# The up-projection of a squared-ReLU feed-forward layer by seven half-sum products instead of eight

## The diff under test

The up products of a pair are taken as a 2x2 block product: two units (rows of blocks) by two halves of K, times two halves of K by two token groups of 350. Seven products of half K and one group, of sums and differences of the blocks, replace the eight (Strassen's form):

- p1 = (A11+A22)(B11+B22), p2 = (A21+A22)B11, p3 = A11(B12-B22), p4 = A22(B21-B11), p5 = (A11+A12)B22, p6 = (A21-A11)(B11+B12), p7 = (A12-A22)(B21+B22)
- C11 = p1+p4-p5+p7, C12 = p3+p5, C21 = p2+p4, C22 = p1-p2+p3+p6

A is the weights of one pair, B the gained activations. p3 is added onto p5 in PSUM, p7 onto p1 and p2 onto p4, after ScalarE has copied the first of the two out; GpSimd forms the rest of C22 in SBUF. The third token group (348 columns) is computed as before, in `ga` and `gb`. A pair is thus 7 x 4 x 3 + 2 x 8 x 3 = 132 matmuls in place of 144, over 16 pairs. The sums of the weights (five a pair, 128 x 512) are made on GpSimd and then split by ScalarE and VectorE; the sums of the activations are made and split once, before and during the first pair. `W` is loaded for the next pair when both slots are split and the five sums are split. All 16 up pairs come first, with code written out for each pair; each squared tile (1,048 columns) is stored to DRAM, and for the down pairs the tiles come back by chunks of eight and are split then. The down products are as before, all 16 pairs one after another.

```diff
+        fu_pe = Steps(sem("fu_pe"), ["ga", "p5", "p1", "p3", "p4", "p7", "p2", "p6", "gb"])
+        fu_act = Steps(sem("fu_act"), ["e5", "e1", "c12", "e4", "c21", "sqa", "sqb"])
+        fu_dve = Steps(sem("fu_dve"), ["ga", "c11", "ra", "c22", "rb", "gb"])
+        fu_pool = Steps(sem("fu_pool"), ["f1", "d", "f2", "f3"])
+        S_ORDER = ("s5", "s1", "s7", "s2", "s6")
+        us_raw, us_hi, us_lo = sem("us_raw"), sem("us_hi"), sem("us_lo")
...
+        RA = [norms[1][0][:, 0], norms[1][1]]
+        RB = [norms[1][0][:, 1], norms[2][2]]
...
+            def store_a(n):
+                sp.wait_ge(fu_act.sem, fu_act.after(n, "sqa"))
+                sp.dma_start(ff_dram[2 * n], RA[n % 2][:, 0:TS]).then_inc(ra_st[n % 2], 16)
+
+            def store_b(n):
+                sp.wait_ge(fu_act.sem, fu_act.after(n, "sqb"))
+                sp.dma_start(ff_dram[2 * n + 1], RB[n % 2][:, 0:TS]).then_inc(rb_st[n % 2], 16)
+
+            def load_ff(c, k):
+                n = (KT * c + k) // 2
+                sp.wait_ge((rb_st if k % 2 else ra_st)[n % 2], 16 * (n // 2 + 1))
+                sp.dma_start(FSC[c % 2][1][k][:, 0:TS].bitcast(F32), ff_dram[KT * c + k]).then_inc(tile_in[k], 16)
+
+            for n in range(N_UP):
+                for s in (1, 0):
+                    sp.wait_ge(w_split[s], V_FF0 + n + (PV_RW - V_BR0 + 1))
+                sp.wait_ge(us_lo, len(S_ORDER) * (n + 1))
+                for s in range(2):
+                    load_w(V_FF0 + n + 1, s, wait=False)
+                if n:
+                    store_b(n - 1)
+                if n < N_UP - 1:
+                    store_a(n)
+            for k in range(KT):
+                sp.wait_ge(fu_pe.sem, fu_pe.after(N_UP - 1, FS_FREE[k]))
+                load_ff(0, k)
+                if k == 5:
+                    store_a(N_UP - 1)
+            store_b(N_UP - 1)
+            for c in range(FF_CH):
+                for j in range(KT // 2):
+                    v = V_DN0 + KT // 2 * c + j
+                    if v + 1 < PAIRS:
+                        for s in range(2):
+                            reload(v + 1, s)
+                    if c + 1 < FF_CH:
+                        if j == 0 and c == 0:
+                            sp.wait_ge(fu_dve.sem, fu_dve.after(N_UP - 1, "gb"))
+                            sp.wait_ge(fu_pe.sem, fu_pe.after(N_UP - 1, "gb"))
+                        if j == 0 and c:
+                            sp.wait_ge(unit_done, 2 * (V_DN0 + KT // 2 * c))
+                        for k in (2 * j, 2 * j + 1):
+                            load_ff(c + 1, k)
...
+            def product(n, name, weights, bank, more=False):
+                for k in range(KH):
+                    if n == 0:
+                        t_wait("t" + name[1], k)
+                    for wh, xh in ((0, 0), (0, 1), (1, 0)):
+                        last = pe.matmul(PS[:, bank, 0:G], weights[wh][:, k * P:(k + 1) * P],
+                                         TSUM["t" + name[1]][xh][k], start=(not more and k == 0 and wh + xh == 0),
+                                         stop=(k == KH - 1 and wh == 1), skip_group_check=True)
+                fu_pe.done(last, name)
+
+            def tail_group(n, name, weights, bank):
+                for k in range(KT):
+                    if n == 0:
+                        t_wait("g2", k)
+                    for wh, xh in ((0, 0), (0, 1), (1, 0)):
+                        last = pe.matmul(PS[:, bank, 0:TS - 2 * G], weights[wh][:, k * P:(k + 1) * P],
+                                         TEND[xh][k][:, 0:TS - 2 * G], start=(k == 0 and wh + xh == 0),
+                                         stop=(k == KT - 1 and wh == 1))
+                fu_pe.done(last, name)
+
+            def half(ws, x):
+                return [w[:, x * KH * P:(x + 1) * KH * P] for w in ws]
+
+            for n in range(N_UP):
+                pe.wait_ge(w_split[0], V_FF0 + n + (PV_RW - V_BR0 + 1))
+                if n:
+                    pe.wait_ge(fu_dve.sem, fu_dve.after(n - 1, "ga"))
+                else:
+                    pe.wait_ge(evac[0], V_FF0 - PV_FILL)
+                tail_group(n, "ga", WUP[0], 0)
+                s_wait(n, "s5")
+                if n:
+                    pe.wait_ge(fu_act.sem, fu_act.after(n - 1, "c12"))
+                product(n, "p5", SSUM["s5"], 1)
+                if n == 0:
                     pe_norm(pe, 1, (0, 1))
-                if k == 7:
+                s_wait(n, "s1")
+                if n:
+                    pe.wait_ge(fu_dve.sem, fu_dve.after(n - 1, "c11"))
+                product(n, "p1", SSUM["s1"], 2)
+                pe.wait_ge(fu_act.sem, fu_act.after(n, "e5"))
+                product(n, "p3", half(WUP[0], 0), 1, more=True)
+                if n == 0:
                     pe_norm(pe, 1, (2,))
-
-            pe_unit_split(pe, V_FF0, 0, HS, summed)
-            pe_unit_split(pe, V_FF0, 1, HS)
-
-            def pe_up(c, j):
-                pe_unit_split(pe, KT * c + j + V_FF0, 0, HS)
-                pe_unit_split(pe, KT * c + j + V_FF0, 1, HS)
-
-            def pe_down(c, pairs=KT // 2):
-                v0 = KT * c + (V_FF0 + KT // 2)
-
-                pe_unit_split(pe, v0, 0, FS, lambda k: pe.wait_ge(ff_ready, KT * c + (k + 1)))
-                pe_unit_split(pe, v0, 1, FS)
-                with pe.Fori(1, pairs) as j:
-                    pe_unit_split(pe, j + v0, 0, FS)
-                    pe_unit_split(pe, j + v0, 1, FS)
-
-            with pe.Fori(1, KT // 2) as j:
-                pe_up(0, j)
-            pe_down(0)
-            with pe.Fori(1, FF_CH - 1) as c:
-                with pe.Fori(0, KT // 2) as j:
-                    pe_up(c, j)
-                pe_down(c)
-            with pe.Fori(0, KT // 2) as j:
-                pe_up(FF_CH - 1, j)
-            pe_down(FF_CH - 1, KT // 2 - 1)
+                pe.wait_ge(w_split[1], V_FF0 + n + (PV_RW - V_BR0 + 1))
+                if n:
+                    pe.wait_ge(fu_act.sem, fu_act.after(n - 1, "c21"))
+                else:
+                    pe.wait_ge(evac[1], V_FF0 - PV_FILL)
+                product(n, "p4", half(WUP[1], 1), 3)
+                s_wait(n, "s7")
+                pe.wait_ge(fu_act.sem, fu_act.after(n, "e1"))
+                product(n, "p7", SSUM["s7"], 2, more=True)
+                s_wait(n, "s2")
+                pe.wait_ge(fu_act.sem, fu_act.after(n, "e4"))
+                product(n, "p2", SSUM["s2"], 3, more=True)
+                s_wait(n, "s6")
+                if n:
+                    pe.wait_ge(fu_dve.sem, fu_dve.after(n - 1, "c22"))
+                product(n, "p6", SSUM["s6"], 4)
+                if n:
+                    pe.wait_ge(fu_dve.sem, fu_dve.after(n - 1, "gb"))
+                tail_group(n, "gb", WUP[1], 5)
+            pe.sem_inc(unit_done, 2 * N_UP)
+
+            for c in range(FF_CH):
+                v0, x = V_DN0 + KT // 2 * c, FSC[c % 2]
+                pe_unit_split(pe, v0, 0, x, lambda k: pe.wait_ge(ff_ready, KT * c + (k + 1)))
+                pe_unit_split(pe, v0, 1, x)
+                with pe.Fori(1, KT // 2 - (c == FF_CH - 1)) as j:
+                    pe_unit_split(pe, j + v0, 0, x)
+                    pe_unit_split(pe, j + v0, 1, x)
+            FS = FSC[(FF_CH - 1) % 2]
...
+                if k >= KH:
+                    if k > KH:
+                        act.wait_ge(ut_raw, 3 * (k - KH))
+                    act.activation(g_raw.rearrange("p a b -> p (a b)"), XT[:, k - KH, 0:2 * G], ACT.Identity,
+                                   scale=par[:, V_NF + k - KH:V_NF + k - KH + 1]).then_inc(ut_g, 1)
                 act.wait_ge(evac[s], j + (V_OUT0 - PV_FILL + 1))
-                act.activation(HS[0][:, k], XT[:, k, :], ACT.Identity,
-                               scale=par[:, V_NF + k:V_NF + k + 1]).then_inc(h_hi, 1)
+                t_high("g2", k)
+                if k >= KH:
+                    t_high("t5", k - KH)
                 act_square(act, 1, k, s)
-            act_rms(act, 1)
-
-            def act_up(c):
-                with act.Fori(0, KT // 2) as j:
+                if k >= KH:
+                    for name in ("t1", "t4", "t3"):
+                        t_high(name, k - KH)
...
+            def s_high(n, name):
+                i = len(S_ORDER) * n + S_ORDER.index(name)
+                act.wait_ge(us_raw, i + 1)
+                act.wait_ge(fu_pe.sem, fu_pe.after(n - 1, "p" + name[1]) if n else 1)
+                act.copy(SSUM[name][0], s_raw[:, i % 2]).then_inc(us_hi, 1)
+
+            def a1_high(n):
+                act.wait_ge(w_in[0], 16 * (V_FF0 + n + 1))
+                act.wait_ge(fu_pe.sem, fu_pe.after(n - 1, "p3"))
+                act.copy(WUP[0][0], W[:, 0]).then_inc(w_hi[0], 1)
+
+            def a2_high(n):
+                act.wait_ge(w_in[1], 16 * (V_FF0 + n + 1))
+                if n:
+                    act.wait_ge(fu_pe.sem, fu_pe.after(n - 1, "gb"))
+                act.copy(WUP[1][0], W[:, 1]).then_inc(w_hi[1], 1)
```

(256 more changed lines are left out.)

160 lines of the change are left out of this document (116 added, 44 removed).

## What the kernel has to compute

```python
D_MODEL = 1024
D_FF = 4 * D_MODEL
def rms_norm(x, g):
    xf = x.astype(jnp.float32)
    y = xf * lax.rsqrt(jnp.mean(xf * xf, axis=-1, keepdims=True) + RMS_EPS)
    return (y * g.astype(jnp.float32)).astype(x.dtype)
...
    x = x + merged @ lw['w_out']
    h2 = rms_norm(x, lw['norm_ffn'])
    x = x + jnp.square(jax.nn.relu(h2 @ lw['w_ffn_up'])) @ lw['w_ffn_down']
```

## Baseline

| what | value |
|---|---|
| median of 3 runs | 2036.27 us (2033.21 to 2037.9) |
| the profiled execution: its own time | 2034.67 us |
| its span in the trace | 2032.8 us |
| TensorE busy, share of the span | 1960.0 us, 96% |
| VectorE / ScalarE / GpSimd busy | 987.0 us (49%) / 624.9 us (31%) / 199.1 us (10%) |
| TensorE in the stretch 1400 to 1800 us | busy 400.00 of 400.00 us, granted clock 1.00 |
| VectorE / ScalarE / GpSimd in that stretch | 103.50 / 71.29 / 0.00 us |
| DMA share and rate in that stretch | 0.14, 45 GB/s |
| the chain of waits from 1270 to 1420 us | TensorE alone, 98.9% of it unit products, 1.2% the norm's matmuls |

### One profiled run, no edit

How to read it: one execution, slowest core, us unless ns; L and a number is a source line. 1 busy time by engine, 2 the same in 40 slices (tenths; PEclk the granted TensorE clock), 3 DMA queues, 4 the chain that set the end, 5 groups by cost and what they waited for, 6 DMA issues and landing times.

```text
span 2032.8 us, 40619 instructions
## 1 busy us (share of the span) xinstructions
PE 1960.0 (96%) x16426; PEld 1819.6 (90%) x16426; DVE 987.0 (49%) x1541; ACT 624.9 (31%) x991; POOL 199.1 (10%) x177
## 2 busy tenths in 40 slices
PE   7999999999999998999999999999999999999997
PEld 7997679999999998965568999999999999999996
DVE  6556766666666666257776653331232223213334
ACT  5114433333233333245455532320122012102213
POOL 0000202222222221221110000000000000000000
PEclk9999999999999998999999999999999999999999
DMA  4212711122223326557464621111111111111112
GB/s 176 84 41 110 267 51 50 45 59 61 61 72 103 102 77 178 152 186 250 132 239 158 232 82 41 42 52 42 42 52 42 48 45 41 52 41 43 50 42 85
DMA packets 112978, 189.45 MB, mean 93 GB/s; under 512 B 62982, under 2 KB 66342, under 8 KB 111542
## 3 DMA queue, kind: packets, MB, share of 16 engines
q1 hardware_dynamic: 110550, 179.15, 27.6%
q10 hardware_dynamic: 2304, 8.50, 1.3%
HBM read 149.83 MB, written 37.79 MB: 92 GB/s over the span
## 4 chain that ended last, share of the span: by engine, by line
PE 72%; issue 14%; DVE 7%; DMA 2%; SPq 2%; ACT 2%; POOL 1%; DVEq 0%; ACTq 0%; POOLq 0%
PE ps L294 45%; PE ps L384 5%; PE ps L386 4%; PE ps L385 4%; PE ps L1036 2%; PE ps L1037 1%; PE ps L1067 1%; SPq L833 1%; DVE arena L1930 1%; DMA normed<-in_vp 1%; DVE arena L1923 1%; POOL w_fill_low L589 1%; PE ps L1224 1%; PE ps L1150 1%; PE ps L1283 1%
## 5 line engine op out<-in xcount | busy, mean ns | idle before, releaser
L294 PE MATMUL ps<-h_high,wb_split 128*128 128x350 f32 (+1 forms) x1536 | 290.6, 324 | 0.0
L294 PE MATMUL ps<-ff_high,wb_split 128*128 128x350 f32 x1488 | 280.3, 323 | 0.0
L304 ACT CAST wb_split<-weights 128x1024 fp32r<-128x1024 f32 x88 | 92.2, 1047 | 592.9 <-PE ps L294 592.9
L294 PEld LDWEIGHTS ps<-h_high,wb_split 128*128 128x128 f32 x1536 | 254.6, 189 | 0.4
L294 PEld LDWEIGHTS ps<-ff_high,wb_split 128*128 128x128 f32 x1488 | 246.7, 189 | 0.0
L2266 DVE TENSOR_TENSOR arena<-arena,ps 128x1050 f32 (+1 forms) x39 | 48.7, 1249 | 311.1 <-PE ps L294 311.1
L294 PE MATMUL ps<-ff_low,wb_split 128*128 128x350 f32 x744 | 160.6, 324 | 0.0
L2347 POOL TENSOR_TENSOR arena<-arena,constants 64x512 f32<-64x512 f32 x100 | 121.6, 1216 | 331.8 <-DVE arena L1923 321.9
L386 PE MATMUL ps<-fill_high,w_fill_low 128*128 128x350 f32 x468 | 152.9, 327 | 0.0
L2283 DVE SCALAR_TENSOR_TENSOR squares<-ps,arena 128x1050 f32<-128x1050 f32 x32 | 40.1, 1252 | 220.2 <-PE ps L294 209.8
L294 PEld LDWEIGHTS ps<-ff_low,wb_split 128*128 128x128 f32 x744 | 127.1, 189 | 0.0
(11 more groups left out here) (348 smaller groups left out, 3672.5 us busy)
## 6 DMA issues: line engine op xcount, KB each, us to landing
weights<-in_wu SPq DMA_DIRECT2D x122, 512.0 KB, 3.5
normed<-in_vp SPq DMA_DIRECT2D x64, 260.0 KB, 4.8
normed<-in_kp SPq DMA_DIRECT2D x64, 256.0 KB, 5.4
arena<-chunk_dram SPq DMA_DIRECT2D x10, 1248.0 KB, 6.8
arena<-gate_dram SPq DMA_DIRECT2D x16, 525.0 KB, 4.0
chunk_dram<-arena SPq DMA_DIRECT2D x12, 520.0 KB, 5.0
chunk_dram<-fox SPq DMA_DIRECT2D x12, 520.0 KB, 4.6
arena<-samp_dram SPq DMA_DIRECT2D x10, 512.0 KB, 7.2
```

Of the source, the lines that this page charges most:

```text
L294: last = pe.matmul(PS[:, 3 * s + g, 0:n], ws[s][wh][:, k * P:(k + 1) * P], tile_of(x[xh], k)[:, g * G:g * G + n], start=(k == 0 and wh + x ...
L304: act.copy(of[0][s][0], W[:, s]).then_inc(w_hi[s], 1)
```

## Timing with the edit

Change in run time: +0.79%.

The changed kernel takes 2053.14 us (median of 4 runs, 2051.51 to 2056.45) beside 2036.88 us for the kernel before: ratio 1.0079, 95% interval 1.0065 to 1.0093. It is slower by 16 us, where 2022 us (2009 to 2042) had been forecast.

A forecast was written before the change was run, and what follows sets the result against it. TensorE, without a gap, was taken to bound the feed-forward part: 2036 - 31 (fewer matmuls) + 16 (first two pairs) + 1 (turn to down pairs) = 2022 us, range 2009 to 2042 us.

The forecast's parts named there:

- The saving: Feed-forward up pairs: 192 fewer matmuls at 0.161 us each save 30.9 us, all of it on the path.
- one PSUM bank for twelve in a row: Up products: accumulating in one bank instead of rotating over three should cost nothing, at 0.160 us an interval.
- the steady pairs run at TensorE's rate: Steady up pairs: 21.2 us each, with little slack; weights land some 8 us in, wanted at about 11.
- strongest rival: Up pairs: GpSimd's sums, two splits and single weight buffer outlast 21.2 us; 3 us more a pair, about 2055 us; slower 0.14.
- The term for the first two pairs: First and second up pairs: waits for sums, norm, splits and the second pair's weights give back together about 16 us.
- s5 behind the last tile's sums: Start of the first pair: its first products wait for the last residual tile's sums and this sum, estimated 3 us.
- the products behind the norm and the activation splits on ScalarE: First pair: p7, p2 and p6 wait behind the norm, its table loads and the splits of t7, t2, t6; estimated 7 us.
- 5 to 6 us for the second pair: Second pair's weights load only after s6 of the first is split; landing, cast and sums trail TensorE, over two pairs.
- The turn to the down products: From up to down pairs: costs about 1 us, since the squared tiles come back early.
- the DRAM traffic costs nothing: Stores and reloads of squared tiles: the extra DRAM traffic finds the queues 14% busy, with no term in the sum.

## Afterwards

### Why the prediction was wrong

The changed kernel took 2053.14 us, 16 us more than the kernel before, where 2022 us had been forecast.

**The saving was right.** The forecast took 192 matmuls off TensorE at 0.161 us each, 30.9 us. The matmuls do run at that rate, with one PSUM bank for twelve in a row: a pair without a wait lasts 21.20 us for 132 of them.

**The main cause: about 49 us of new waits against 31 us saved.** From the end of the out projection to the last residual addition the kernel before took 732.0 us and the changed one 749.6. Less 30.9 it should have been 701.1. The 48.5 us between are, by TensorE's timeline (with an error of about 1 us): 19.1 in the first pair (42.05, less 21.2 and the 1.8 of the norm's matmuls that were there before), 12.0 in the second (33.24 less 21.2), 11.9 in the next thirteen (287.5 less 13 x 21.2), and 6.4 at the turn to the down products.

**The step "the steady pairs run at TensorE's rate" failed.** The forecast had the next pair's raw weights land 8 us into a pair and be wanted at about 11, and put GpSimd's five sums and four combinations at about 10 us. In a pair of the changed kernel in which TensorE had to wait the weights land 10.2 us in, as their load starts 4.5 us in and both slots together take 5.7 us, and the nine GpSimd operations take 13.1 us. With one raw buffer these do not run side by side; they follow each other in a ring. The load takes 5.8 to 6.1 us, the nine operations, one right behind the other, 13.1 to 13.2, and the cast of the last sum with the cast and subtraction of the second unit's weights 3.0; only then is the buffer free for the next load. Over twelve pairs a round took 21.9 to 22.2 us, with no wait for TensorE in it, and the mean of pairs three to fifteen came to 22.1 us instead of 21.2. TensorE meets the ring ahead of p2: ScalarE, in order, splits the sum s1 before it copies p4 out of PSUM, and p2 waits for that copy. To move only this copy was not tried; by these rows it would leave the ring as long as it is.

With a second raw buffer and nothing else changed, the pairs took 21.20 us and the kernel 2033.81 us; that shows the single buffer to be the main cause of the loss behind the first pair, 20 of 30 us. With GpSimd's sums left out instead, the buffer single and the products of other numbers, the pairs took 21.20 us too and the kernel 2027.59 us; VectorE's subtractions were shorter as well in that run, 917 ns in place of 1183. So neither load nor sums are the cause alone: they add up in one ring, which is 0.9 us longer than TensorE's 21.2 us. Two smaller parts of the ring were not tested by themselves. GpSimd's nine operations would take 10.2 us without VectorE beside them, by an estimate from single ones that ran so (5 x 1.29 and 4 x 0.94 us). And the one load with no store of a squared tile queued behind it, in the first pair, took 5.2 us, and its round 21.2 us. The forecast named this ring as its strongest rival, at 3 us a pair; it was there, at 0.9 us.

**The term for the first two pairs was mis-sized: 16 us forecast, 31 measured.** The forecast found the waits and priced each too low. It had 3 us for s5 behind the last tile's sums, where TensorE's breaks were 4.0; 7 us for the products behind the norm and the activation splits on ScalarE, where they were 10.0; and 5 to 6 us for the second pair, which lost 12.0. About 5 us more went in the first pair because TensorE worked at half clock behind the breaks, and for that the sum had no term. In the second pair p3 waited 7.4 us for the copy of p5. That copy stood on ScalarE behind the cast of the second pair's last weight sum, and GpSimd's nine operations up to that sum could begin only when the weights had landed, 41 us after the first pair's start. With the second buffer this pair fell from 33.2 to 25.6 us. The norm's place mattered less than the forecast had it: moved behind the last activation split, it left the first pair at 42.3 us and took 3.6 us off the second, and no gain of the whole kernel is clear of the noise (2050.64 us). Splitting the activation sums t7 and t2 as soon as they existed, on top of the other repairs, took 5 us off the first pair. Its other 15 us above TensorE's own time stay: breaks ahead of s5, s6 and the second pair's first product, and the clock behind them; what of that could go with another order was not tried.

**The turn to the down products: 1 us forecast, 6.4 measured.** The squared tiles did come back from DRAM early, as forecast. But VectorE split four of them (4.7 us) ahead of the last pair's combination, which releases the PSUM slot. With those four behind it, TensorE's break fell from 3.6 to 1.0 us and the kernel took 2048.63 us. The other 2.7 us are half clock in the down products. It was gone in that run, but also in the one with two weight buffers, whose break was still 3.6 us, so what decides it stays open. That the DRAM traffic costs nothing held for the down products, which took 11.5 to 11.7 us a unit whether squared tiles came back beside them or not, as in the kernel before. For the up pairs it is not shown, since the loads in the ring took 0.6 us or more longer than the one load that had no store behind it.

With the second buffer, the order at the turn, the norm's place and the early splits together the kernel took 2028.34 us, ratio to before 0.9937 (0.9913 to 0.9962). So the seven products do make this kernel faster, by about a third of what they save.

### What to carry to other kernels

Before a fast-product scheme goes into a stage where TensorE never waits, add up the whole ring of a step (release of the raw buffer, load, sums, both splits, the copies that stand between them in an engine's order) and not each engine's busy time: here every engine but TensorE was busy under 60% of the steady pairs and the ring was 0.9 us too long. A second raw buffer is the first repair to look for, even from scraps of memory that are dead in that stage. Price an engine's operations as they run beside the others, not alone. Count the first round by itself, with every operation in each engine's order, and add the half clock behind each long break.

### What the runs showed of the hardware

The granted clock fell behind breaks of a few us. Four windows of the changed kernel, on three products behind a break and on a pair without one (the column ahead of the DMA share is the clock):

```profile
1284.50:1288.00 3.50, 3.47 (x12) 3.47 (x13) 1.71 (x2) 0.00 (x0) 3.50 (x3) 0.53 0.02 5
1303.30:1307.20 3.90, 3.85 (x12) 3.42 (x12) 3.90 (x5) 2.92 (x6) 2.75 (x3) 0.50 0.00 0
1333.60:1337.40 3.80, 3.73 (x13) 3.73 (x14) 0.13 (x1) 0.37 (x2) 0.00 (x0) 0.50 0.71 193
1351.00:1372.00 21.00, 21.00 (x133) 21.00 (x132) 11.78 (x14) 8.16 (x14) 12.08 (x9) 1.00 0.31 102
```

At 0.50 to 0.53 (1.2 of 2.4 GHz) twelve matmuls take 3.5 to 3.9 us in place of 1.9, so each such break of 2.8, 7.6 and 7.4 us cost about 2 us more than itself. The breaks of 1.2 to 1.7 us among the steady pairs left the clock at 1.00. At the turn a break of 3.58 us was followed by half clock in the changed kernel (362.0 us for the down products) and not in the one with two weight buffers (359.3 us). The first 4 us of the down products, in that order:

```profile
1663.90:1667.90 4.00, 3.92 (x13) 3.95 (x14) 3.85 (x5) 1.74 (x2) 0.00 (x0) 0.50 0.62 236
1643.80:1647.80 4.00, 3.93 (x24) 3.96 (x25) 3.85 (x5) 1.76 (x2) 0.00 (x0) 1.00 0.67 243
```

GpSimd and VectorE slowed each other when both read SBUF. In one pair of the kernel with two buffers, the first of two GpSimd sums of 128 x 512 began beside a VectorE operation, the second while VectorE stood idle:

```profile
1528.07 1.94 POOL L2764 TENSOR_TENSOR arena<-w_second,log_forget 128x512 f32<-128x512 f32 x1
1529.97 1.29 POOL L2764 TENSOR_TENSOR arena<-log_forget 128x512 f32<-128x512 f32 x1
...
1527.91 0.94 DVE L2589 SCALAR_TENSOR_TENSOR squares<-squares,arena 128x700 f32<-128x700 f32 x1
1530.69 2.47 DVE L2576 TENSOR_TENSOR s_halves<-arena,s_halves 128x512 fp32r<-128x512 f32 x2 [1.84 <-ACT s_halves L1923]
```

In the changed kernel VectorE's subtraction for a weight sum took 1183 ns on average, 917 ns with GpSimd's sums left out, and 0.69 us where GpSimd was idle. GpSimd's sums took 1.6 us on average, not the 1.2 us that the forecast had taken from another GpSimd operation of the kernel before (64 x 512 there, 128 x 512 here). The Trainium skill ("SBUF — State Buffer", section "Who interferes with whom") says that a VectorE instruction with two inputs in SBUF contends with a GpSimd instruction that reads SBUF, as its second input comes through a read interface that both share; these numbers agree with it in kind. With two weight buffers both engines were slowed in the same way and the pairs still took 21.20 us. With the single buffer, GpSimd's 13.1 us in the ring, against the estimated 10.2 alone, are by that estimate part of what makes the ring outlast TensorE.
